# The dilated decode of a hybrid decoder step in four column groups

**Profiler page.** The page is one execution under the profiler, slowest core; times in us unless marked ns, Lnnn a source line. Parts: engine busy times, 40 slices in busy tenths (PEclk is TensorE's granted clock), DMA queues, the critical chain, the costliest instruction groups (busy, mean ns, idle before and its releaser), DMA issues. The chain is left out here.

```text
span 624.4 us, 11686 instructions; the slowest of 8 cores (619.3 to 624.4 us)
## 1 busy us (share of the span) xinstructions
PE 588.1 (94%) x4762; PEld 530.3 (85%) x4762; DVE 273.0 (44%) x680; ACT 198.0 (32%) x439; POOL 82.1 (13%) x106
## 2 busy tenths in 40 slices
PE   2999999999999999999999999899989799999995
PEld 3999999887878878878898888687789699999994
DVE  3783886413563346543474157524332522222002
ACT  4774253323423324423423334224232210001110
POOL 2030220121221333332122121000000000000000
PEclk9999999999999999999999999989999799999998
DMA  7996516632466658695444342299766488888980
GB/s 203 315 303 234 158 37 186 219 136 68 136 181 207 202 141 247 208 267 168 169 148 130 113 135 68 76 297 300 234 203 237 139 279 283 287 281 285 298 274 36
DMA packets 34437, 123.14 MB, mean 197 GB/s; under 512 B 5536, under 2 KB 9152, under 8 KB 31392
## 3 DMA queue, kind: packets, MB, share of 16 engines
q1 hardware_dynamic: 24624, 83.24, 41.2%
q0 software_dynamic: 9760, 39.16, 20.9%
HBM read 119.88 MB, written 7.96 MB: 205 GB/s over the span
## 5 line engine op out<-in xcount | busy, mean ns | idle before, releaser
L889 PE MATMUL p_z<-p_whi,h_hi 128*128 128x256 f32 x336 | 98.1, 292 | 0.6 <-ACT p_val L1140 0.5
L889 PE MATMUL p_z<-p_whi,h_lo 128*128 128x256 f32 x336 | 94.2, 280 | 0.0
L889 PE MATMUL p_z<-p_wlo,h_hi 128*128 128x256 f32 x336 | 94.2, 280 | 0.0
L1673 PE MATMUL m_b<-m_h,ring 128*128 128x136 f32 x704 | 84.9, 285 | 3.9 <-DVE m_h L1788 3.9
L1673 PEld LDWEIGHTS m_b<-m_h,ring 128*128 128x128 f32 x704 | 84.4, 195 | 4.3 <-issue 4.0
L869 PE MATMUL p_z<-h_hi,p_whi 128*128 128x344 f32 (+1 forms) x224 | 72.8, 325 | 2.9 <-ACT p_kT L1120 2.4
L889 PEld LDWEIGHTS p_z<-p_whi,h_hi 128*128 128x128 f32 x336 | 63.2, 188 | 8.9 <-ACT p_val L1140 4.8
L869 PE MATMUL p_z<-h_lo,p_whi 128*128 128x344 f32 (+1 forms) x224 | 70.3, 314 | 0.0
L869 PE MATMUL p_z<-h_hi,p_wlo 128*128 128x344 f32 (+1 forms) x224 | 70.3, 314 | 0.0
L889 PEld LDWEIGHTS p_z<-p_wlo,h_hi 128*128 128x128 f32 x336 | 63.3, 188 | 0.0
L889 PEld LDWEIGHTS p_z<-p_whi,h_lo 128*128 128x128 f32 x336 | 63.3, 188 | 0.0
(11 more groups left out here) (269 smaller groups left out, 859.0 us busy)
## 6 DMA issues: line engine op xcount, KB each, us to landing
ring<-w_own SPq DMA_DIRECT2D x94, 512.0 KB, 5.1
p_raw<-w_sections SPq DMA_DIRECT2D x13, 1024.0 KB
old_win_sample<-state_win POOLq DMA_DIRECT2D x8, 512.0 KB, 8.4
p_kT<-w_sections SPq DMA_DIRECT2D x3, 1024.0 KB, 14.7
p_pages<-xT SPq DMA_DIRECT2D x4, 516.0 KB, 15.5
p_prob<-w_sections SPq DMA_DIRECT2D x2, 1024.0 KB, 7.0
p_pages<-w_sections SPq DMA_DIRECT2D x2, 1024.0 KB, 9.8
b_kT<-win_kT SPq DMA_DIRECT2D x1, 1664.0 KB, 16.6
```

Source lines behind the costliest of these rows:

```text
L889: mm = nc.tensor.matmul(z[:, 0:CW], a[:, k, tok], b[:, k, :], start=(k == 0 and part_ == 0), stop=(k == KT - 1 and part_ == 2))
L1673: mm = nc.tensor.matmul(out, w[:, k * P:(k + 1) * P], h2[:, k, :], start=(k == 0), stop=(k == KT - 1))
```

**Starting point.**

| what | value |
|---|---|
| time, median of 3 runs | 627.02 us (625.92 to 628.87) |
| the profiled execution: its time, and the span of its slowest core | 626.26 us, 624.4 us |
| spans of the 8 cores | 619.3 to 624.4 us |
| busy share: TensorE, VectorE, ScalarE | 94%, 44%, 32% |
| mask added (L1471), maximum (L1474), 32 rows x 1760 | 1.97 us, 1.97 us |
| exponentials (L1208), 32 rows x 1792 | 1.79 us |
| squares and sums of the outputs (L1523, L1525) | 1.23 us, 1.22 us |
| window's values: issue, and issue to landing | 409.9 us, 18.1 and 19.3 us |
| TensorE waits in the stretch 414 to 462 us | 0.8 us, for L1406 |

**Task.**

```python
def dilated_attn_sample(q, k, v, buf, dil):      # n=8 sequences, t=8 tokens, 4 heads of 64
    kc = concatenate([buf[:, :, 0], k]); vc = concatenate([buf[:, :, 1], v])
    idx = keep + arange(t)[:, None] - dil * arange(129)[None, :]
    sc = einsum('bthe,btjhe->bhtj', q, kc[:, idx]) * 64 ** -0.5
    m = max(sc); p = exp(sc - m); den = sum(p)
    o = einsum('bhtj,btjhe->bthe', p / den, vc[:, idx]); lse = m + log(den)

def combine_groups(outs, lses):                  # one softmax over the keys of all three groups
    y = sum(softmax(lses)[..., None] * outs)     # (n, t, 4 * 64)

m = sigmoid(ga) * oa + sigmoid(gb) * (y @ w_b_up)
x = x + rmsnorm(m @ w_out); x = x + swiglu_ffn(x)
```

**Patch.** The four pieces of scores are made side by side: piece j is written by the column group j of TensorE to partitions 32j to 32j+31 of one bank, and the products of the four groups are issued in turn. Mask, exponentials and turnings then work on 128 partitions by 512 columns. Since each of the 32 rows now lies in four pieces, its maximum is joined across them: the four partial maxima are turned by one product (`b_across`), VectorE takes the largest of each four, and a product with a matrix of ones (`b_spread`) brings it to all 128 partitions. The values are again made in four column groups; the four partial outputs are not added before the last product (`b_pick`), which sums over partitions. The four partial denominators are added and spread by a product with a 0/1 matrix (`b_same`) that VectorE builds from the identity. The mask, the head selector and the token selector are loaded to four sets of partitions by 12 transfers in place of 3. In the list of steps the two new turnings, the picks, the root and the output scaling take new places between the gates.

```diff
 PRODUCTS = ("q", "k", "v", "d_score", "d_values", "gate", "b_score", "b_values", "b_pick")
-TURNS = ("turn_k", "turn_a", "values", "d_turn", "turn_ob", "b_turn", "d_pick", "d_back", "turn_o")
+TURNS = ("turn_k", "turn_a", "values", "d_turn", "turn_ob", "b_across", "b_spread", "b_turn", "d_pick", "d_back", "turn_o")
 GATES = U_GATE
...
         steps += [("score", v, 0), ("exp", v, 0), ("values", u, 0), ("scale", u, 0)]
-        steps += gates(4, 5) + [("combine", v, 0)] + gates(5, 6) + [("b_score", j, 0) for j in range(len(DB_PIECES))]
+        steps += gates(4, 5) + [("combine", v, 0)] + gates(5, 6) + [("b_score", 0, 0)]
         steps += [("turn_a", v, g) for g in range(turns_of(v))] + gates(6, 7) + [("b_max", 0, 0)] + gates(7, 8)
-        steps += [("d_norm", 0, 0), ("values", v, 0), ("scale", v, 0), ("o_square", 0, 0)]
-        steps += gates(8, 9) + [("b_turn", 0, 0), ("d_pick", 0, 0)] + gates(9, 10) + [("b_values", 0, 0)]
-        steps += [("root", 0, 0)] + gates(10, 11) + [("b_pick", 0, 0), ("o_scale", 0, 0), ("sigmoid", 0, 0)]
-        steps += gates(11, GATES) + [("d_back", 0, 0), ("turn_o", 0, 0), ("turn_o", 1, 0), ("sigmoid", 1, 0)]
+        steps += [("d_norm", 0, 0), ("values", v, 0), ("scale", v, 0), ("b_across", 0, 0)] + gates(8, 9)
+        steps += [("b_spread", 0, 0), ("o_square", 0, 0), ("d_pick", 0, 0)] + gates(9, 10) + [("b_turn", 0, 0)]
+        steps += gates(10, 11) + [("root", 0, 0), ("b_values", 0, 0), ("o_scale", 0, 0)]
+        steps += gates(11, 12) + [("b_pick", 0, 0), ("sigmoid", 0, 0)]
+        steps += gates(12, GATES) + [("d_back", 0, 0), ("turn_o", 0, 0), ("turn_o", 1, 0), ("sigmoid", 1, 0)]
         return steps
...
             w_lo = sb(early, "p_wlo", [P, KT, CW], F32R)
-        late = (("b_mask", DB_COLS), ("b_scores", DB_COLS), ("b_head", BW), ("b_o", BW))
-        b_mask, b_sc, b_head, b_o = (sb(ctx, name, [ROWS_B, w])[:, :] for name, w in late)
-        assert sum(w for _, w in late) == 2 * KT * CW
+        late = (("b_mask", 512), ("b_scores", 512), ("b_head", BW), ("b_o", BW), ("b_same_row", P), ("b_best", P + 32),
+                ("b_peak", 8))
+        b_mask, b_sc, b_head, b_o, b_same, b_best, b_peak = (sb(ctx, name, [P, w])[:, :] for name, w in late)
+        sb(ctx, "b_rest", [P, 2 * KT * CW - sum(w for _, w in late)])
+        LAST_SEEN = DB_SEEN - 3 * 512
         SLICES = 4
...
                                                                       "ring"))
-        b_pT = taken(kT[2][:, :, :].rearrange("p c n -> p (c n)"), 0, NTB + 1, ROWS_B)
-        b_pick = sb(ctx, "b_pick", [ROWS_B, DEC_T])
-        MX, B_BIAS, B_DEN, B_REC = range(4)
-        b_st = sb(ctx, "b_st", [ROWS_B, 4])
+        b_pT = taken(kT[2][:, :, :].rearrange("p c n -> p (c n)"), 0, 4, P)
+        b_pick = sb(ctx, "b_pick", [P, DEC_T])
+        B_DEN, B_ZERO, MX, B_BIAS, B_REC = range(5)
+        b_st = sb(ctx, "b_st", [P, 5])
 
...
             sp.dma_start(b_kT[:, :, :], d["win_kT"]).then_inc(s_kin, 16)
-            for dst, name in ((b_mask, "c_win_mask"), (b_head, "c_head"), (b_pick[:, :], "c_pick")):
-                sp.dma_start(dst, d[name]).then_inc(s_bcst, 16)
+            for j, piece in enumerate(DB_PIECES):
+                rows_ = slice(32 * j, 32 * j + 32)
+                sp.dma_start(b_mask[rows_, 0:piece.stop - piece.start], d["c_win_mask"][:, piece]).then_inc(s_bcst, 16)
+                sp.dma_start(b_head[rows_, :], d["c_head"]).then_inc(s_bcst, 16)
+                sp.dma_start(b_pick[rows_, :], d["c_pick"]).then_inc(s_bcst, 16)
             sp.dma_start(keep["sel"][:, :, :], d["c_sel"]).then_inc(s_bcst, 16)
...
         CONSTS = 16 * 4
-        B_CONSTS = 16 * (5 + -(-NTB // KT))
+        B_CONSTS = 16 * (3 * 4 + 2 + -(-NTB // KT))
         SET = 9
...
                     pe.wait_ge(s_kin, 16)
-                    piece = DB_PIECES[n]
-                    us = range(piece.start // P, min(piece.stop // P, NTB))
-                    runs = [(g, [u * P for u in us if DB_TILES[u][0] == g]) for g in range(NG)]
-                    parts = [(g, b_kT[:, :, c[0]:c[-1] + P], c[0], len(c) * P) for g, c in runs if c]
-                    if n == len(DB_PIECES) - 1:
-                        parts += [(g, keep["kTnB"][:, :, g, :], DB_KEYS + 32 * g, 32) for g in range(NG)]
-                    for g, keys, col, w in parts:
-                        cols = slice(col - piece.start, col - piece.start + w)
+                    rounds = []
+                    for j_, piece in enumerate(DB_PIECES):
+                        us = range(piece.start // P, min(piece.stop // P, NTB))
+                        runs = [(g, [u * P for u in us if DB_TILES[u][0] == g]) for g in range(NG)]
+                        parts = [(j_, g, b_kT[:, :, c[0]:c[-1] + P], c[0] - piece.start, len(c) * P) for g, c in runs if c]
+                        if j_ == len(DB_PIECES) - 1:
+                            parts += [(j_, g, keep["kTnB"][:, :, g, :], DB_KEYS + 32 * g - piece.start, 32)
+                                      for g in range(NG)]
+                        rounds.append(parts)
+                    for at_ in range(max(map(len, rounds))):
                         for pair in range(2):
-                            mm = nc.tensor.matmul(z[0:ROWS_B, cols], keep["qsB"][:, pair, g, :], keys[:, pair, :],
-                                                  start=(pair == 0), stop=(pair == 1))
+                            for parts in rounds:
+                                if at_ >= len(parts):
+                                    continue
+                                j_, g, keys, col, w = parts[at_]
+                                mm = nc.tensor.matmul(z[32 * j_:32 * j_ + 32, col:col + w], keep["qsB"][:, pair, g, :],
+                                                      keys[:, pair, :], start=(pair == 0), stop=(pair == 1))
                     mm.then_inc(s_z, 1)
+                elif kind == "b_across":
+                    pe.wait_ge(s_bm, 3)
+                    nc.tensor.matmul(t[0:8, 0, :], b_peak, ident[:, :], start=True, stop=True).then_inc(s_turn, 1)
+                elif kind == "b_spread":
+                    pe.wait_ge(s_bm, 4)
+                    nc.tensor.matmul(t[:, 0, 0:2], b_best[0:8, 0:P], keep["ones"][0:8, 0:2], start=True, stop=True)\
+                      .then_inc(s_turn, 1)
                 elif kind == "b_turn":
                     pe.wait_ge(s_be, 1)
-                    flat = t[:, :, :].rearrange("p b n -> p (b n)")
-                    for b in range(NTB + 1):
-                        mm = nc.tensor.transpose(flat[:, b * ROWS_B:(b + 1) * ROWS_B], b_sc[:, b * P:(b + 1) * P],
-                                                 ident[0:ROWS_B, 0:ROWS_B])
+                    for b in range(4):
+                        mm = nc.tensor.transpose(t[:, b, :], b_sc[:, b * P:(b + 1) * P], ident[:, :])
                     mm.then_inc(s_turn, 1)
...
                     pe.wait_ge(s_bcst, B_CONSTS)
-                    for b in range(NTB + 1):
-                        v = w_raw[b // KT][:, b % KT, :] if b < NTB else keep["vnB"][:, :]
-                        mm = nc.tensor.matmul(z[0:ROWS_B, 0:BW], b_pT[:, b, :], v, start=(b == 0), stop=(b == NTB))
-                    mm.then_inc(s_z, 1)
+                    pe.wait_ge(s_bm, 6)
+                    for i_ in range(4):
+                        for q in range(4):
+                            b = 4 * q + i_
+                            if b > NTB:
+                                continue
+                            v = w_raw[b // KT][:, b % KT, :] if b < NTB else keep["vnB"][:, :]
+                            nc.tensor.matmul(z[32 * q:32 * q + 32, 0:BW], b_pT[:, i_, 32 * q:32 * q + 32], v,
+                                             start=(i_ == 0), stop=(b + 1 > NTB or i_ == 3))
+                    nc.tensor.matmul(z[:, BW:BW + 2], b_same, b_st[:, B_DEN:B_DEN + 2], start=True, stop=True).then_inc(s_z, 1)
                 elif kind == "b_pick":
...
                     act.wait_ge(s_z, j + 1)
-                    piece = DB_PIECES[n]
-                    nc.scalar.activation(b_sc[:, piece], z[0:ROWS_B, 0:piece.stop - piece.start], ACT.Copy).then_inc(s_evac, 1)
-                elif kind == "b_max":
-                    act.wait_ge(s_bm, 3)
+                    nc.scalar.activation(b_sc[0:96, :], z[0:96, :], ACT.Copy)
+                    nc.scalar.activation(b_sc[96:P, 0:LAST_SEEN], z[96:P, 0:LAST_SEEN], ACT.Copy).then_inc(s_evac, 1)
+                elif kind == "b_spread":
+                    act.wait_ge(s_tcd, by_dve.index(step) + 1)
                     nc.scalar.activation(b_sc, b_sc, ACT.Exp, scale=SCALE, bias=b_st[:, B_BIAS:B_BIAS + 1],
...
                     act.wait_ge(s_z, j + 1)
-                    act.wait_ge(s_bm, 4)
-                    nc.scalar.activation(b_o, z[0:ROWS_B, 0:BW], ACT.Copy, scale=b_st[:, B_REC:B_REC + 1]).then_inc(s_evac, 1)
+                    act.wait_ge(s_bm, 7)
```

(43 more changed lines are left out.)

**After the run.** The edit saved 0.6% of the run time.

The changed kernel takes 623.95 us (median of 6 runs, 621.51 to 624.47) against 627.24 us for the kernel before beside it; the ratio is 0.994 with a 95% interval of 0.9919 to 0.9962. That is 3.3 us faster, where 7.3 us were forecast, and outside the range of 617.5 to 622.3. Gates, and the weight tiles that they take, are counted from 0.

A forecast was written before the change was run, and what follows sets the result against it. TensorE was taken as the limit around the dilated decode: 3.7 (scores) + 4.3 (values) + 0.4 (turnings) - 0.6 (small products) - 0.5 (waits) = 7.3 us, from 627.0 to 619.7 us, range 617.5 to 622.3.

The forecast's parts named there:

- The column groups overlap: Dilated decode's scores and values: four column groups run side by side, saving 3.7 us on scores and 4.3 on values.
- The new small products cost about 0.6 us and their round trips stay behind the gates: Joining the pieces: three small products add 0.6 us on TensorE; gate products of 1.9 us each cover their round trips.
- the terms before the allowance for waits: Dilated decode on TensorE: scores 3.7, values 4.3 and turnings 0.4 us saved, less 0.6 us for three small products.
- What the change saves or adds in TensorE's own work should show one for one, as long as no new wait opens: Around the dilated decode: TensorE, busy throughout at full clock, is the limit, so its work changes reach the end time.
- its tightest points: Copy of turned probabilities ahead of the values, and landing of window values before the mask; 0.5 us allowed for waits.
- the two windows of the kernel before: Two stretches of the window table around the dilated decode, read as TensorE busy throughout with the clock fully granted.

**Why the prediction was wrong.**

**The column groups overlap: right.** The forecast took the rate of the paged decode's values, 16 instructions in 1.07 us, for the new products. The scores fell from 6.15 to 1.92 us (2.4 forecast), the values from 6.23 to 1.92 (1.9 forecast), the turnings from 1.05 to 0.60. The Trainium skill ("TensorE: Matmul & The Clock Gate", Part 3) reports 2.38 times for three column tiles side by side; here no run has three, and 28 instructions in four groups ran 3.2 times as fast.

**The new small products cost about 0.6 us and their round trips stay behind the gates: right but for 0.3 us, once the loads are out of the way (0.31, 0.31 and 0.25 us, and no wait).** With 1.7 MB less to load (the window's keys left out, their tile set to zero), TensorE waited for none of them on any core, and the stretch from the first score to the last gate took 28.2 us on the 11 of 16 cores (two profiles) without a wait, against 36.3 us in the kernel before. That is 8.1 us, where the terms before the allowance for waits gave 7.8.

**"What the change saves or adds in TensorE's own work should show one for one, as long as no new wait opens", with 0.5 us allowed for waits: this step failed.** Waits rose from 0.7 to 3.9 us a core in the mean of that stretch, and on seven of the eight cores the clock fell behind them (0.90 to 0.95 of full speed from 425 to 460 us, 1.00 before), which makes up the other 2.2 of the 6.1 us between the changed kernel's 34.3 us and the 28.2 without waits. Gate 8 (the ninth of the gate products) waits for its weight tile on every core: it started 35.2 us after the first weight tile's issue in the mean of the cores, against 35.4 before the change, though 4.2 us of scores were gone ahead of it. On the slowest core it was 36.5 us (401.63 to 438.10, core 4) against 36.7 (400.82 to 437.55, core 0). Next to nothing of what was saved ahead of gate 8 was kept. Behind it the slowest core's work fell from 23.8 us (437.55 to 461.39) to 21.1 (438.10 to 459.20): the values' 4.3 and the turnings' 0.45, less about 0.6 for the products that join the pieces and 1.5 for gate 8 at half clock, 3.48 in place of 2.02 us. Waits and clock together cost 5.4 us more than before in the mean of the cores, where 0.5 was allowed. The forecast had named the wait of the mask for the window's values among its tightest points; the waits for the maxima behind it were 1.1 to 2.9 us on seven cores.

**The main cause of the small gain is the stream of loads.** Weight tiles, keys, values, tables and the residual input, some 9.2 MB up to the end of gate 8's tile, come through one queue; from 404 to 432 us the DMA engines of the slowest core were all but full, and then, at the short rows of the residual input, busy for a third to a half of the time at 91 to 113 GB/s. That tile lands 35.1 us after the first issue in the mean of the cores (34.4 before). TensorE had 3.1 us to spare there on the slowest core of the kernel before, 0.4 to 1.4 us on four others, and none on the last three, which already waited 1.6 to 1.9 us; the change took 4 us from the work ahead of it. And on its slowest core the tile landed 36.3 us after the first issue, 2.8 us later than on the slowest core before; why it comes later there than on others stays open. That the loads are the cause is shown by the run with 1.7 MB less, where both the waits and the lost clock vanish on most cores: the stretch took 28.6 and 29.1 us in the mean of its two profiles, against 34.3. Its undisturbed executions took 617.9 to 619.9 us on a chip where the one such execution of the kernel before took 625.7, a gain of some 7 us in place of 3.3. The same omission left the kernel before at 36.4 us for the stretch. The slowest cores of that kernel have nothing to gain from earlier loads; those of the changed one have.

**What else was thought of.** The nine additional small transfers are a minor part: with the tables in three transfers gate 6's tile landed 1 to 2 us sooner and the stretch stayed at 34.0 us. The wait of the mask for the window's values is a part of the same queue: with the mask no longer waiting for them the waits for the maxima vanished and gate 8 waited 2.6 to 5.4 us for its tile, the stretch 35.2 us. (The cores of one profile lie 7 to 10 us apart in the stretch, so that 34.0, 34.3 and 35.2 are not told apart.) Loads in a better order (tiles of gates 6 and 7 ahead of the tables, the residual input behind) brought 31.6 us in the mean but 34.7 on the slowest core, and 622.9 to 624.6 us in all.

The sign could be had from the rows that were read: the two windows of the kernel before show a DMA share of 1.02 and 0.98 with TensorE full. They were read for TensorE alone. Two engines at their limit at once means that shortening one's work is worth the other's slack, here 3 us on one core, 0.4 to 1.4 on four and nothing on three.

**What to carry to other kernels.**

- Before work is taken from a saturated TensorE, look at the DMA share of the same stretch, and subtract for the next loads that are waited for the landing from the use, on every core. As long as the landing doesn't move, that slack bounds what can be gained ahead of each of them; only what is saved behind the last one that is late counts in full.
- A wait that replaces saved work can cost more than its length: in the mean of the cores 3.9 us of waits brought 2.2 us of lost clock with them.
- When one wait of a queue is removed, ask what is next in the same queue: here the waits of gate 6 and of the maximum were taken away in part or in whole by three edits of the loads, and each time TensorE waited at gate 8 instead.

**What the runs showed of the hardware.**

- The clock: many gates behind waits of 1.4 to 4.1 us ran in 3.5 to 4.0 us instead of 2.0, while single waits of 1.6 to 1.9 us in the kernel before (cores 1, 2 and 7) left the granted clock at 1.00 from 425 to 460 us, and so did one of 3.1 us on core 0 with the mask no longer waiting for the values (its gate 8 took 2.09 us). The length of a wait alone doesn't tell the two apart; what does these runs don't show.
- Short rows slow the stream: with the tables under way (418 to 422 us on core 4) the DMA engines were as busy as ever (0.97) and moved 171 GB/s, against 334 at 408 to 412 us. The Trainium skill ("DMA: Bandwidth & Descriptors", "Why small descriptors are slow") names a fixed overhead per packet and descriptor; the trace agrees on the slowing and doesn't show its cause.
- The issue of a load can block the queue: the residual input's second part (32-byte rows) held the issuing engine for 12.2 us before and 13.0 us after the change, so that gate 8's weight tile was not even issued before 425.8 and 429.2 us on the slowest cores. With that load moved behind the tile of gate 13, gate 8's was issued 9 us sooner in the mean and landed only 2 us sooner: the late issue was a small part of the late landing.
